# Values products ahead of the new block's query-key products at the beginning of an attention slot

## The chip, the cores and the metric

One core of a Trainium2 chip runs the whole program. The metric is the device time of one execution in microseconds (us), the median of several runs. Five engines work side by side, each through its own list of instructions in order: TensorE (PE, matrix products; its weight loads are shown apart as PEld), VectorE (DVE), ScalarE (ACT), GpSimd (POOL) and SyncE (SP, which issues most transfers). They wait for each other by semaphores.

## The reference

Two layers of an encoder run over 1024 new frames of one stream and 64 frames of a second stream that has 256 cached ones. Layer 0 has four heads of differential attention (kind A below) and eight of forgetting attention (kind B, in pairs), layer 1 has sixteen heads of banded attention (kind C, in pairs). Every layer ends with a squared-ReLU MLP. Cut to the attention:

```python
def diff_attention(q, k, v, q_pos, k_pos, lam):              # A
    s = jnp.einsum('bqhmd,bkhmd->bmhqk', q, k) * (DK_A ** -0.5)
    p = jax.nn.softmax(jnp.where(visible, s + bias, NEG_INF), axis=-1)
    w = p[:, 0] - lam * p[:, 1]
    return jnp.einsum('bhqk,bkhd->bqhd', w, v)

def forgetting_attention(q, k, v, cum_q, cum_k, ...):         # B
    s = jnp.einsum('bqhd,bkhd->bhqk', q, k) * (DK_B ** -0.5)
    p = jax.nn.softmax(jnp.where(visible, s + decay, NEG_INF), axis=-1)
    return jnp.einsum('bhqk,bkhd->bqhd', p, v)

def chunk_band_attention(q, k, v, q_pos, k_pos, table):       # C
    s = jnp.einsum('bqhd,bkhd->bhqk', q, k) * (HEAD_DIM ** -0.5)
    p = jax.nn.softmax(jnp.where(visible, s + bias, NEG_INF), axis=-1)
    return jnp.einsum('bhqk,bkhd->bqhd', p, v)
```

In A each head has two maps of scores; in B and C the two maps are the two heads of a pair. The output of A is normalised per row before the output projection.

## The kernel before

The program is a chain of sections: T0 (first projections), ATT (attention; in what follows one pass of its loop, of one A head or one pair of B or C heads, is called a head), OUT (output projection) and FF (MLP). There are 16 heads in this sense: four A, four B and eight C. In 14 of them PE computes the projections for the head that comes next, and in the last B and the last C it computes the first part of the output projection (`sec.proj` is false there).

A head treats nine blocks of 128 queries (one of them the 64 frames of the second stream) in an order from the longest to the shortest, in eleven slots, s = 0 to 10. In slot s PE runs, as written by hand in the loop over `s` and `p`:

- `scores(s)`, lines 1448 to 1460: the query-key products of block s, both maps, in three parts each (high and low halves of the operands), into PSUM banks 2 to 5;
- `outputs(s - 2)`, line 1499 in A and 1503 in B and C: the values products of the block of two slots ago, from its transposed weights PT, into bank 6;
- some projection products (line 1372; `SLOT_END` says how many by the end of each slot), and 11/20 of the way through them `turn_output(s - 3)` (line 1510, in A alone: the transpose of a finished output) and `turn(s - 1)` (line 1485: the transposes of the weights PR of the block of one slot ago, into banks 2 to 5 again). Then the rest of the projection products.

DVE's list for slot s is: for each map a pass over the scores (line 1164: adds the bias, writes PR, takes the maximum; its last part reads an accumulator into M) and the negated maximum (line 1169); then the copy of output s − 2 (line 1187 in B and C; in A line 1195, which writes ON, and its norm, line 1197); the copy of one half of the turned weights (line 1177, in B and C); the sums and the scaling of PR (lines 1204 to 1214); and copies of projections. ACT takes the exponentials (line 808), the copy of the other turned weights (line 817) and, in A, of the turned output (line 825).

The waits that matter here: both `scores(s)` and `outputs(s - 2)` wait until the turned weights of block s − 2 are copied out (tA, tD); a pass of DVE waits for the last query-key product of its map (S); `turn(s - 1)` waits until both passes over block s are done (ttr), as it writes into the banks that they read; `turn_output(s - 3)` waits until DVE's line 1195 of output s − 2 is done (oe).

Of the kernel before, what the change touches and what calls it, by code (L numbers as in the profile page):

```python
# [50 lines left out]
def slot_products(kind, s):  # L51

    p0, p1 = SLOT_END[kind][s - 1] if s else 0, SLOT_END[kind][s]
    return p0, p0 + (min(VALUES_AT, p1) if s == 0 else (p1 - p0) * 11 // 20), p1
# [29 lines left out]
def key_tiles(kind, b):  # L84

    _, k0, n, _ = block_of(kind, b)
    first = SAMPLE if b == SAMPLE else k0 // P
    return [(o, min(P, n - o), first + o // P) for o in range(0, n, P)]
# [177 lines left out]
def build_program(nc, x_in, w_in, gains_in, subg_in, bf_in, lam_in, kcache, vcache, logf_cache, alibi, rel_bias,  # L266
# [4 lines left out]
    with ctx:  # L271
# [101 lines left out]
        def wait(eng, name, value):  # L373

            if not isinstance(value, int) or value > 0:
                eng.wait_ge(sem[name], value)
# [32 lines left out]
        def turned(kind, b, m):  # L409

            tiles = key_tiles(kind, b)
            full = sum(v == P for _, v, _ in tiles)
            out = []
            if full:
                out.append((PT[:, m, 0:full, :].rearrange("p t q -> p (t q)"), both(m)[:, 0:full * P]))
            if full < len(tiles):
                out.append((PT[0:N_SAMPLE, m, full, :], both(m)[0:N_SAMPLE, full * P:(full + 1) * P]))
            return out
# [909 lines left out]
        def _(pe):  # L1328
# [38 lines left out]
            def product(bank, w, c, slot, k, m, src, tiles, lo):  # L1367

                t, p = m // 3, m % 3
                wt = (WH, WH, WL)[p][slot][:, (k + t) * P:(k + t + 1) * P]  # L1370
                xt = ct((src, lo[0], src)[p], c, t + (0, lo[1], 0)[p])
                return pe.matmul(bank[:, 0:w], wt, xt, start=m == 0, stop=m == 3 * tiles - 1, skip_group_check=False)  # L1372
# [9 lines left out]
            def weights(sec, i, u):  # L1382

                per = {"ATT": 3, "FF": 8}.get(sec.kind, 0)
                pe.wait_ge(sem["wlo"], sec.pick(i, sec.unit + u + 1, per))
# [7 lines left out]
            for sec in SECTIONS:  # L1393
# [29 lines left out]
                elif sec.kind == "ATT":  # L1423
# [3 lines left out]
                    with runs(pe, sec) as i:  # L1427
                        def emptied(k):

                            wait(pe, "tA", sec.at(i, "tA", k))  # L1430
                            wait(pe, "tD", sec.at(i, "tD", min(k, sec.per["tD"])))
# [32 lines left out]
                        def turn_values():  # L1464

                            pe.wait_ge(sem["oe"], sec.at(i, "oe"))
                            pe.wait_ge(sem["oa"], sec.at(i, "oa"))
                            pe.wait_ge(sem["evD"], sec.at(i, "evD"))
                            for t in range(8):
                                pe.transpose(ps[:, 6 + t // 4, t % 4 * P:(t % 4 + 1) * P], VT[:, t * P:(t + 1) * P], ident[:, :])  # L1470
                            pe.transpose(ps[0:N_SAMPLE, 1, 0:P], VT[:, N_PROMPT:TOK], ident[:, :]).then_inc(sem["T"], 1)

                        def turn(k):

                            if k < 8:
                                pe.wait_ge(sem["ttr"], sec.at(i, "ttr", 2 * (k + 2)))
                            else:
                                emptied(k + 1)
                            if kind == "A":
                                pe.wait_ge(sem["comb"], sec.at(i, "comb", k + 1))  # L1480
                            else:
                                pe.wait_ge(sem["sc"], sec.at(i, "sc", 2 * k + 2))
                            for m in range(1 if kind == "A" else 2):
                                for n, (o, v, _) in enumerate(key_tiles(kind, sec.order[k])):
                                    ins = pe.transpose(both(m)[0:v, n * P:(n + 1) * P], PR[:, k % 2, m, o:o + v], ident[:, :])  # L1485
                            ins.then_inc(sem["T"], 1)

                        def outputs(k):
                            emptied(k + 2)
                            wait(pe, "oe", sec.at(i, "oe", k))  # L1490
                            if kind == "A":
                                wait(pe, "oa", sec.at(i, "oa", max(k - 1, 0)))
                            if sec.order[k] == SAMPLE:
                                pe.wait_ge(sem["vc"], sec.at(i, "vc", 16))
                            tiles = key_tiles(kind, sec.order[k])
                            for n, (o, v, t) in enumerate(tiles):
                                ends = dict(start=n == 0, stop=n == len(tiles) - 1)
                                if kind == "A":
                                    ins = pe.matmul(ps[:, 6, 0:P], PT[0:v, 0, o // P, :], V[0:v, t, :], **ends)
                                    continue  # L1500
                                for m in range(2):
                                    f = slice(64 * m, 64 * m + 64)
                                    ins = pe.matmul(ps[f, 6, 0:P], V[0:v, t, f], PT[0:v, m, o // P, :], **ends)  # L1503
                            ins.then_inc(sem["pv"], 1)

                        def turn_output(k):
                            pe.wait_ge(sem["on2"], sec.at(i, "on2", k + 1))
                            wait(pe, "oa", sec.at(i, "oa", k))
                            pe.wait_ge(sem["oe"], sec.at(i, "oe", min(k + 2, 9)))
                            pe.transpose(ps[:, 6, P:2 * P], ON[:, k % 2, :], ident[:, :]).then_inc(sem["ot"], 1)  # L1510

                        for s in range(11):
                            p0, turn_at, p1 = slot_products(sec.pace, s)
                            for p in range(p0, p1 + 1):
                                if s < 9 and p == p0:
                                    scores(s)
                                if s >= 2 and p == p0:
                                    outputs(s - 2)
                                if p == turn_at:
                                    if kind == "A" and s >= 3:  # L1520
                                        turn_output(s - 3)
                                    if s == 0:
                                        turn_values()
                                    elif s < 10:
                                        turn(s - 1)
                                if p == p1:
                                    break
                                t, m = PRODUCTS[sec.pace][p]
                                if sec.proj:
                                    c, u, bank = t % 3, t // 3, 7 if t == 8 else t % 2  # L1530
                                    if m == 0:

                                        pe.wait_ge(sem["evD"], sec.at(i, "evD", {0: -2, 1: -1, 8: 0}.get(t, t - 1)))
                                        if t == 1:

                                            pe.wait_ge(sem["tA"], sec.at(i, "tA", 1))
                                        if c == 0:
                                            weights(sec, i, u)
                                else:
                                    c, u, bank = 0, t % 4, (0, 1, 7)[t % 3]  # L1540
                                    if m == 0 and t < 3:
                                        pe.wait_ge(sem["evD"], sec.at(i, "evD"))
                                    elif m == 0:
                                        pe.wait_ge(sem["evA"], sec.at(i, "evA", t - 2))
                                    if m == 0:
                                        weights(sec, i, t)
                                    if t == 0 and m % 3 == 0:
                                        o = m // 3
                                        name = "olo" if o < 7 else "o7l"
                                        pe.wait_ge(sem[name], sec.at(i, name, o + 1 if o < 7 else 1))  # L1550
                                ins = product(ps[:, bank, :], CHUNKS[c][1], c, u, 0, m, XH, KT_D, (XL, 0))
                                if m == N_MM - 1:
                                    ins.then_inc(sem["D"], 1)
# [149 lines left out]
```

## Time and profile before

| | us |
|---|---|
| median of 3 runs | 2905.43 (2904.01 to 2905.63) |
| the profiled execution | 2903.92 |
| its span, first to last instruction | 2901.9 |
| PE busy | 2812.2 |
| DVE busy | 1440.8 |
| ACT busy | 870.6 |

The span is what the rows of the trace are counted in; 2.0 us of the profiled execution lie outside it. Busy times of one engine don't add to those of another, since the engines run at the same time. Matmuls overlap each other, so the start of one to the start of the next is the time that it costs, and the time of a row that groups several ends a little later than the next row begins.

### The profile page before, as it was taken

The page shows a single profiled execution, that of the slowest core. Times are in us where ns is not written, and L with a number is a line of the kernel's source. Part 1 is how long each engine was busy: PE and PEld are TensorE (multiplying, and loading weights), DVE is VectorE, ACT ScalarE, POOL GpSimd, SP SyncE. Part 2 cuts the span into 40 slices and gives each one's busy share as a digit, 9 for nine tenths or more (in the row PEclk, how much of TensorE's full clock was granted, in tenths as well). Part 3 has the DMA queues.
Part 4 walks back from the last instruction along what each step waited for, and adds up shares of the span by engine and source line. Part 5 has one row for each costly group of instructions (what it writes and reads, how often), then busy time and mean ns, then how long its engine had stood idle before and what let it go on. Part 6 is the DMA issues. An engine that isn't in the chain of part 4 may idle for free.

```text
span 2901.9 us, 49652 instructions
## 1 busy us (share of the span) xinstructions
PE 2812.2 (97%) x18736; PEld 2695.0 (93%) x18736; DVE 1440.8 (50%) x3498; ACT 870.6 (30%) x1625; POOL 649.9 (22%) x417
## 2 busy tenths in 40 slices
PE   8999999999999999999989999999999999999996
PEld 7888888899999999999988988888999999999996
DVE  6766665557333333333486666665653333333334
ACT  5444434454111111111343434345521111111121
POOL 1111100363212121212330001015422121212123
PEclk9999999999999999999999999999999999999998
DMA  5321211332111110101141111123411111111113
GB/s 182 117 75 57 70 70 69 129 136 105 41 48 49 38 58 29 58 29 58 53 175 60 59 59 59 68 80 125 165 69 37 51 36 51 36 51 41 46 37 123
DMA packets 58717, 210.32 MB, mean 72 GB/s; under 512 B 6968, under 2 KB 16576, under 8 KB 55408
## 3 DMA queue, kind: packets, MB, share of 16 engines
q1 hardware_dynamic: 54928, 173.32, 16.7%
q0 software_dynamic: 3696, 35.73, 3.1%
q8 instruction: 61, 1.00, 0.1%
q14 instruction: 32, 0.26, 0.0%
HBM read 163.36 MB, written 51.97 MB: 74 GB/s over the span
## 4 chain that ended last, share of the span: by engine, by line
PE 83%; issue 9%; DVE 3%; POOL 2%; DMA 1%; ACT 1%; POOLq 0%; DVEq 0%; SPq 0%; ACTq 0%
PE ps L1372 72%; PE ps L1503 3%; PE ps L1485 3%; PE ps L1448 1%; POOL WL L560 1%; PE ps L1458 1%; PE ps L1460 1%; DVE ACC L992 1%; PE ps L1359 1%; DVE XL L1002 1%; POOL stats L631 1%; POOL XL L648 1%; DVE WL L1036 0%; PE ps L1352 0%; DMA XL<-o_scr 0%
## 5 line engine op out<-in xcount | busy, mean ns | idle before, releaser
L1372 PE MATMUL ps<-XH,WH 128*128 128x384 f32 (+1 forms) x3096 | 1029.3, 332 | 24.3 <-DVE WL L1036 12.4
L1372 PE MATMUL ps<-XL,WH 128*128 128x384 f32 (+1 forms) x3096 | 1032.2, 333 | 0.0
L1372 PE MATMUL ps<-XH,WL 128*128 128x384 f32 (+1 forms) x3096 | 1022.1, 330 | 0.0
L560 POOL TENSOR_TENSOR WL<-WS,WH 128x1024 fp32r<-128x1024 f32 x188 | 452.2, 2406 | 1721.9 <-ACT WH L703 1531.9
L1372 PE MATMUL ps<-U,WH 128*128 128x384 f32 (+1 forms) x3072 | 753.9, 329 | 0.0
L1372 PEld LDWEIGHTS ps<-XH,WH 128*128 128x128 f32 x3096 | 586.2, 189 | 37.6 <-issue 30.9
L1372 PEld LDWEIGHTS ps<-XL,WH 128*128 128x128 f32 x3096 | 586.3, 189 | 11.9 <-issue 11.8
L1372 PEld LDWEIGHTS ps<-XH,WL 128*128 128x128 f32 x3096 | 585.9, 189 | 5.1 <-issue 5.1
L1372 PEld LDWEIGHTS ps<-U,WH 128*128 128x128 f32 x3072 | 544.0, 188 | 0.0
L1372 PE MATMUL ps<-U,WL 128*128 128x384 f32 (+1 forms) x1536 | 504.9, 329 | 0.0
L703 ACT CAST WH<-WS 128x1024 fp32r<-128x1024 f32 x209 | 217.9, 1045 | 660.7 <-PE ps L1372 645.3
L1317 DVE TENSOR_TENSOR ACC<-ps,ACC 128x384 f32<-128x384 f32 (+1 forms) x336 | 178.3, 535 | 432.6 <-PE ps L1372 432.6
L808 ACT ACTIVATE PR<-PR,NM 128x640 f32<-128x640 f32 (+8 forms) x288 | 206.7, 718 | 337.7 <-DVE NM L1169 328.7
L1297 DVE SCALAR_TENSOR_TENSOR TU<-ps,RB 128x384 f32<-128x384 f32 (+1 forms) x192 | 102.8, 535 | 407.9 <-PE ps L1372 407.9
L1372 PEld LDWEIGHTS ps<-U,WL 128*128 128x128 f32 x1536 | 288.4, 188 | 0.0
L932 ACT ACTIVATE U<-TU 128x384 fp32r<-128x384 f32 (+1 forms) x192 | 97.6, 509 | 596.7 <-DVE TU L1297 596.7
L1164 DVE CUSTOM_DVE_ANT_0 PR<-ps,BIAS 128x640 f32<-128x640 f32 (+8 forms) x288 | 196.2, 681 | 70.1 <-issue 68.4
L1177 DVE COPY PT<-ps 128x640 f32<-128x640 f32 (+7 forms) x120 | 73.8, 623 | 196.0 <-PE ps L1485 195.7
L1485 PE MATMUL ps<-ident,PR 128*128 128x128 f32 (+1 forms) x996 | 134.2, 275 | 1.3 <-DVE M L1164 1.3
L817 ACT COPY PT<-ps 128x640 f32<-128x640 f32 (+8 forms) x160 | 85.1, 542 | 156.4 <-PE ps L1485 156.1
L1485 PEld LDWEIGHTS ps<-ident,PR 128*128 128x128 f32 (+1 forms) x996 | 115.9, 141 | 8.2 <-DVE M L1164 3.3
L1503 PE MATMUL ps<-PT,V 128*64 128x128 f32 (+1 forms) x1680 | 117.3, 280 | 2.5 <-ACT PT L817 2.5
(124 smaller groups left out, 2168.7 us busy)
## 6 DMA issues: line engine op xcount, KB each, us to landing
WS<-w_in SPq DMA_DIRECT2D x209, 512.0 KB, 4.5
k_out<-KT SPq DMA_DIRECT2D x16, 672.0 KB, 3.0
x_scr<-XRES POOLq DMA_DIRECT2D x6, 1536.0 KB, 5.4
XRES<-x_scr POOLq DMA_DIRECT2D x6, 1536.0 KB, 7.9
v_out<-VT SPq DMA_DIRECT2D x16, 544.0 KB, 4.9
o_scr<-OT SPq DMA_DIRECT2D x14, 544.0 KB, 2.7
BIAS<-nc_scr SPq DMA_DIRECT2D x8, 672.0 KB, 4.9
toep_scr<-rel_scr SPq DMA_DIRECT2D x1, 5120.0 KB, 23.3
```

Source lines behind the costliest of these rows:

```text
L560: pool.tensor_tensor(WL[u][:, :], WS[STAGE[u]][:, :], WH[u][:, :].bitcast(f32), ALU.subtract)\
L703: act.copy(WH[u][:, :], WS[st][:, :]).then_inc(sem["whi"], 1)
L808: act.activation(PR[:, s % 2, m, 0:n], PR[:, s % 2, m, 0:n], ACT.Exp, bias=NM[:, q:q + 1], accum_out=L[:, q:q + 1]).then_inc(sem["ex"], 1)
L817: ins = act.copy(dst, src)
L932: act.activation(ct(U, c, u), TU[:, t % 2, 0:w], ACT.Square).then_inc(sem["uhi"], 1)
L1164: dve.tensor_tensor_reduce(out=PR[:, s % 2, m, 0:n].rearrange("p (b w) -> p b w", b=nb), in0=ps[:, 2 + 2 * m:2 + 2 * m + nb, 0:n // nb], i ...
L1177: ins = dve.tensor_copy(dst, src)
L1297: dve.scalar_tensor_tensor(out=TU[:, t % 2, 0:w], in0=ps[:, t % 6, 0:w], scalar=0.0, in1=RB[:, o:o + w], op0=ALU.max, op1=ALU.mult).then_i ...
L1317: dve.tensor_tensor(acc, ps[:, v % 6, 0:w], acc, ALU.add).then_inc(sem["evD"], 1)
L1372: return pe.matmul(bank[:, 0:w], wt, xt, start=m == 0, stop=m == 3 * tiles - 1, skip_group_check=False)
L1485: ins = pe.transpose(both(m)[0:v, n * P:(n + 1) * P], PR[:, k % 2, m, o:o + v], ident[:, :])
L1503: ins = pe.matmul(ps[f, 6, 0:P], V[0:v, t, f], PT[0:v, m, o // P, :], **ends)
```

## The change

In the loop over the slots the call of `outputs(s - 2)` comes ahead of that of `scores(s)`. Both still stand at the slot's beginning, ahead of its projection products. Slots 0 and 1 have no `outputs`, slots 9 and 10 no `scores`, so slots 2 to 8 change, in all 16 heads.

```diff
                         for s in range(11):
                             p0, turn_at, p1 = slot_products(sec.pace, s)
                             for p in range(p0, p1 + 1):
+                                if s >= 2 and p == p0:
+                                    outputs(s - 2)
                                 if s < 9 and p == p0:
                                     scores(s)
-                                if s >= 2 and p == p0:
-                                    outputs(s - 2)
                                 if p == turn_at:
```

The lists of DVE, ACT, POOL and SP are the same in both programs. On PE, slot 3 of a C head reads as follows before; the row counts are those of the program, and the trace shows two matmuls for each of the values products.

```order
L376 REGISTER_ALU [waits s_ttr]
L376 REGISTER_ALU [waits s_tA]
L1448 MATMUL ps<-Kh,Qh 128x320 [waits s_tD]
L1448 MATMUL ps<-Kh,Qh 128x320
L1458 MATMUL ps<-Kl,Qh 128x320 x2
L1460 MATMUL ps<-Kh,Ql 128x320 x2
L1448 MATMUL ps<-Kh,Qh 128x320 x2
L1458 MATMUL ps<-Kl,Qh 128x320 x2
L1460 MATMUL ps<-Kh,Ql 128x320 x2
L376 REGISTER_ALU [waits s_tD,s_tA]
L1503 MATMUL ps<-PT,V 64x128 [waits s_oe]
L1503 MATMUL ps<-PT,V 64x128 x9
```

And the same place on PE in the changed program:

```order
L376 REGISTER_ALU [waits s_tA]
L376 REGISTER_ALU [waits s_tD]
L1503 MATMUL ps<-PT,V 64x128 [waits s_oe]
L1503 MATMUL ps<-PT,V 64x128 x9
L1448 MATMUL ps<-Kh,Qh 128x320 [waits s_tD,s_tA,s_ttr]
L1448 MATMUL ps<-Kh,Qh 128x320
L1458 MATMUL ps<-Kl,Qh 128x320 x2
L1460 MATMUL ps<-Kh,Ql 128x320 x2
L1448 MATMUL ps<-Kh,Qh 128x320 x2
L1458 MATMUL ps<-Kl,Qh 128x320 x2
L1460 MATMUL ps<-Kh,Ql 128x320 x2
```

The values products stand ahead of the query-key products, and the wait for the copied-out transposes goes with whichever comes first. The projection products and the turn behind them stand as they did.

Slot 3 of an A head on DVE, the same in both programs (an ISA row is a pass of line 1164 and its accumulator read, or the norm of line 1197):

```order
L1162 MEMSET stats 128x1 [waits s_S]
L1164 ISA PR,M<-ps,BIAS 128x640
L1164 ISA M 128x1
L1169 TENSOR_SCALAR NM<-M 128x1 [waits s_ttr]
L1161 REGISTER_ALU
L1162 MEMSET stats 128x1 [waits s_S]
L1164 ISA PR,M<-ps,BIAS 128x640
L1164 ISA M 128x1
L1169 TENSOR_SCALAR NM<-M 128x1 [waits s_ttr]
L1195 TENSOR_SCALAR ON<-ps,RI 128x128 [waits s_ri,s_ot,s_pv]
```

Here nothing moved: the copy of the output, which waits for the values products (pv), stands behind both passes, which wait for the query-key products (S).

## Rows read from the trace of the kernel before

**Rows 1.** The page: the span, and busy time of each engine.

```profile
span 2901.9 us, 49652 instructions
...
PE 2812.2 (97%) x18736; PEld 2695.0 (93%) x18736; DVE 1440.8 (50%) x3498; ACT 870.6 (30%) x1625; POOL 649.9 (22%) x417
```

**Rows 2.** Busy time by window, one C head: start:end, length, engines, clock, DMA.

```profile
1643.00:1705.00 62.00, 62.00 (x500) 55.82 (x501) 38.60 (x135) 24.75 (x53) 6.83 (x4) 1.00 0.19 67
```

**Rows 3.** Timeline (start, length in us), C head, slot 3.

```profile
1600.55 1.31 PE L1503 MATMUL ps<-PT,V 128*64 128x128 f32 x20
1600.66 0.82 DVE L1164 CUSTOM_DVE_ANT_0 PR<-ps,BIAS 128x640 f32<-128x640 f32 x1
...
1601.79 0.41 PE L1372 MATMUL ps<-XL,WH 128*128 128x320 f32 x1
...
1602.44 0.08 DVE L1164 DVE_READ_ACCUMULATOR2_ANT M<- 128x1 f32 x1
...
1603.24 1.25 PE L1485 MATMUL ps<-ident,PR 128*128 128x128 f32 x10
```

**Rows 4.** Timeline, last C head, slot 8: a turn that waits.

```profile
2011.81 0.08 DVE L1164 DVE_READ_ACCUMULATOR2_ANT M<- 128x1 f32 x1
...
2011.95 1.31 PE L1485 MATMUL ps<-ident,PR 128*128 128x128 f32 x10 [1.26 <-DVE M L1164]
```

**Rows 5.** Timeline, C head, slot 4.

```profile
1608.54 0.08 DVE L1164 DVE_READ_ACCUMULATOR2_ANT M<- 128x1 f32 x1
...
1609.85 1.25 PE L1485 MATMUL ps<-ident,PR 128*128 128x128 f32 x10
```

**Rows 6.** Timeline, A head, slot 2.

```profile
221.13 2.05 PE L1499 MATMUL ps<-V,PT 128*128 128x128 f32 x16
...
223.29 0.08 DVE L1164 DVE_READ_ACCUMULATOR2_ANT M<- 128x1 f32 x1
...
224.93 0.49 PE L1485 MATMUL ps<-ident,PR 128*128 128x128 f32 x3
```

**Rows 7.** Timeline, A head, slot 3.

```profile
230.71 0.35 DVE L1195 TENSOR_SCALAR ON<-ps,RI 128x128 f32<-128x128 f32 x1
...
232.21 0.27 PE L1510 MATMUL ps<-ident,ON 128*128 128x128 f32 x1
...
232.32 0.38 PE L1485 MATMUL ps<-ident,PR 128*128 128x128 f32 x2
```

**Rows 8.** Timeline, A head, slot 6.

```profile
246.53 1.16 PE L1499 MATMUL ps<-V,PT 128*128 128x128 f32 x8
...
247.86 0.35 DVE L1195 TENSOR_SCALAR ON<-ps,RI 128x128 f32<-128x128 f32 x1
...
248.55 0.27 PE L1510 MATMUL ps<-ident,ON 128*128 128x128 f32 x1
```

**Rows 9.** Timeline, A head, slot 7.

```profile
253.56 0.35 DVE L1195 TENSOR_SCALAR ON<-ps,RI 128x128 f32<-128x128 f32 x1
...
254.05 0.30 PE L1510 MATMUL ps<-ident,ON 128*128 128x128 f32 x1 [1.16 <-DVE ON L1195]
...
254.30 0.41 PE L1485 MATMUL ps<-ident,PR 128*128 128x128 f32 x2
```

**Rows 10.** Timeline, B head, slot 2.

```profile
425.64 1.97 PE L1503 MATMUL ps<-PT,V 128*64 128x128 f32 x32
...
427.80 0.08 DVE L1164 DVE_READ_ACCUMULATOR2_ANT M<- 128x1 f32 x1
...
429.54 0.71 PE L1485 MATMUL ps<-ident,PR 128*128 128x128 f32 x5
```

**Rows 11.** PE by window in A heads: start:end, length, PE busy, clock, DMA.

```profile
252.00:254.00 2.00, 0.90 (x6) 1.00 0.00 0
...
272.00:274.00 2.00, 2.00 (x12) 0.50 0.78 313
274.00:276.00 2.00, 2.00 (x11) 0.67 1.00 394
```

## The prediction

> **What bounds the kernel now.** TensorE (PE) is busy for 97% of the span [rows 1], so I did not look for a busier engine but for the instructions that PE waits for inside the attention heads, where the change acts. A window over one head of kind C has PE busy in all of its 62.00 us at the full clock, and VectorE (DVE) in 38.60 [rows 2]: nothing is lost there today, and DVE has a third of its time free. So a change of order can gain next to nothing in such a head. It can lose, if it makes PE wait for something that is now just in time. I therefore read the timeline of single slots, and measured at each turn (the transposes of the block before, line 1485) how long ago the thing that it waits for was done.
>
> The rows of slot 3 of a C head show the pattern [rows 3]. The values products (line 1503, 20 matmuls) begin at 1600.55, right behind the query-key products, and the next projection product begins at 1601.79: they hold PE for 1.24 us. DVE's first bias-and-maximum pass (line 1164) begins at 1600.66, so it starts as soon as the query-key products are through; it was waiting for them. Its second pass ends, with its accumulator read, at 1602.52. The turn begins at 1603.24. The turn waits for that second pass (semaphore ttr in `turn`), since both use the same banks. The pass is done 0.72 us before the turn needs it; I call this the slack. How late a turn is behind the pass when it really waits is seen at the end of the layer: pass done at 2011.89, turn at 2011.95, PE idle 1.26 before [rows 4]. So a bound turn comes 0.06 us behind the pass.
>
> **The change part by part.** Nothing is added or removed: per slot the same query-key products, values products and three changes of matmul form on PE (products to queries-keys to values to products before; products to values to queries-keys to products now; in A two of them in either order). DVE, ScalarE (ACT), GpSimd and the DMA queues keep their order. Two things move.
>
> First, the values products now start earlier by the length of the query-key products. They wait for the copied-out transposes (tA, tD), and so did the query-key products in their place, so PE waits no earlier than before. What this releases, the copy of the output on DVE (lines 1187, 1195), stands in DVE's queue behind both passes of the same slot. So the earlier finish reaches nobody: gain 0.
>
> Second, the query-key products of slots 2 to 8 end later by the length of the values products, and both passes, being bound by them, end later by as much. PE reaches the turn at the same time as before, since the sum of its work ahead is the same. It then waits for (length of the values products) + 0.06 − (slack), where that is positive. Behind it stand the transposes and all later products of the slot; nothing on PE can step ahead. What follows a turn (the copies of the transposes, the scaling, the projections' copies) hangs on the turn, and moves with it. ACT's exponentials end about a transposing group after the second pass, so they don't come between. The wait is therefore lost, slot by slot.
>
> *Kind C, 7 heads.* Slot 3: 1.24 + 0.06 − 0.72 = 0.58 us [rows 3, 4]. Slot 2 has blocks of the same 640 keys and the same 20 matmuls, so I take the same 0.58. In slot 4 DVE's passes are shorter (512 keys): done 1608.62, turn 1609.85, slack 1.23, wait 0.07 [rows 5]. In slots 5 to 8 the passes and the values products both shrink with their blocks, and I take 0. A turn that waited also pays the weight load that was hidden before: 10 transposes take 1.31 us after a wait and 1.25 without [rows 3, 4], 0.06 for each of two slots. Together 1.35 us a head, 9.4 for seven.
>
> *Kind A, 4 heads.* The values products are full tiles: a group of 16 takes 2.05 us and one of 8 takes 1.16 [rows 6, 8], so 0.111 each, and the five slots 2 to 6 hold 16, 14, 12, 10 and 8 of them: 1.78, 1.55, 1.33, 1.11, 0.89. In slot 2 the pass is done at 223.37 and the turn comes at 224.93: slack 1.56, wait 0.28 [rows 6]. From slot 3 on an output's transpose (line 1510) stands ahead of the turn and waits for DVE's line 1195, which comes only behind the second pass. In slot 3 line 1195 is done at 231.06 and line 1510 starts at 232.21, slack 1.15 [rows 7]; in slot 6 it is done at 248.21 against 248.55, slack 0.34 [rows 8]. Where it is bound today, in slot 7, it comes 0.14 behind line 1195 (253.91 and 254.05), and the turn 0.25 behind that, against 0.11 in slot 3 [rows 7, 9]. So slot 3 waits 1.55 + 0.14 − 1.15 = 0.54 and slot 6 waits 0.89 + 0.14 − 0.34 = 0.69; for the two between I take the mean, 0.62 each. That is 2.47; with 0.14 more for each of the four (0.56), 0.28 and 0.06 for slot 2, and 0.1 for slots 7 and 8 (in slot 7 DVE is late for another reason and the delay is mostly hidden), a head pays 3.5 us, four pay 13.9.
>
> *Kind B, 3 heads.* Slot 2: 32 matmuls in 1.97 us, less the 0.07 by which such a row overlaps the next product (1.31 against 1.24 in C), are 1.90; slack from 427.88 to 429.54 is 1.66; wait 0.30 [rows 3, 10]. In slots 3 to 7 the values products shrink by four matmuls from slot to slot and the passes with them, and I take a wait of 0.1 each. That makes 0.8 a head, 2.4 in all.
>
> *The two last heads* (`sec.proj` false) have another pace, and PE waits there for transfers and GpSimd in places. I bound them by nothing (all hidden) and by 7 us (two heads at A's price), and take 4, the middle, since some of their turns come right behind the pass already.
>
> Sum: 13.9 + 9.4 + 2.4 + 4 = 29.7 us. The profiled execution took 2903.92 us, so it would take 2933.6; the median shown is 1.5 us above it, so **2935 us**.
>
> The one price that no row shows is the direct step from values to query-key products in B and C (half-width columns to half-height rows). The known steps lie between no pause (projection to transposes) and about 0.1 us. I take 0.1, as with the other steps, so the count of three is kept; with none, the passes end 0.1 earlier and the sum falls by some 7 us (seven slots in ten heads). The Trainium skill, "TensorEngine Tiling (Array Packing)", Key Properties, says that a change of tiling mode drains TensorE. By it the new step costs what the others do and the sum stays; no run here shows this step.
>
> **The rivals.** (a) *The waits shake the clock.* At the end of an A head, where PE waits several times in a row, the next window of 2 us is at a granted clock of 0.50 and the one behind at 0.67 [rows 11], that is 1.2 GHz for most of it: 1.0 + 0.7 = 1.7 us lost. If each of the 16 new waits in slots 3 to 6 of A caused one such fall: 16 × 1.7 = 27 more, 2962. Against it: the wait of 1.16 us in slot 7 [rows 9] stands in a window at 1.00 [rows 11]. The Trainium skill, "TensorE: Matmul & The Clock Gate", in its section on a second failure mode, says that a PE which idles briefly between groups of matmuls often enough swings between both levels; the trace agrees only at the heads' ends.
>
> (b) *The shift is hidden.* If DVE were late with its passes anyway, they would not move with the query-key products: then 2905, no change. That holds in slot 7 of A alone; in the other slots the first pass starts within 0.1 us of the end of its products.
>
> (c) *Faster.* Line 1510 is bound today by line 1195 in slot 7 of A. If the earlier values products brought line 1195 forward, slot 7 would get back its wait of 1.16 us in each A head [rows 9], and B and C would lose nothing if their passes were read first: 2905 − 4.6 = 2901. It decides at DVE's order: line 1195 would have to come ahead of the passes, and it doesn't.
>
> (d) *Not what it says.* The order of the compiled program shows the move in every slot from 2 to 8 and in nothing else, so I give it nothing of its own.
>
> **How the numbers follow.** Forecast 0.87; clock 0.06; hidden 0.04; faster 0.03. The range: if all shifts were 0.2 us smaller (no pause at the new step, a shorter one at the first), A would pay 2.3 a head, C 0.9, B 0.1, and with nothing for the last heads the sum is 9.2 + 6.3 + 0.3 = 15.8, or 2921; with all 0.2 larger A pays 4.7, C 2.0, B 2.0, and with 7 for the last heads it is 18.8 + 14 + 6 + 7 = 46, or 2951. That span leaves out the three rivals. A measurement of this kernel can tell some 0.2% (6 us) from no change; even the low end is beyond it. Faster 0.03, same 0.05, slower 0.92.
>
> **What would show it.** In the profile after, the first pass in slot 3 of C should begin some 1.2 us further from the slot's start, the turn 0.06 behind the second pass's end, with PE idle about 0.6 named after line 1164; in A line 1510 should wait for line 1195 in slots 3 to 7. The waits of PE for lines 1164 and 1195 should add up to some 25 us more. A C head should be 1.35 us longer, an A head 3.5, the dense stages equal. It would be wrong if the turns still came without idle time, or if the windows of the heads showed a lower clock.

## The result, and the profile after

| | before | after |
|---|---|---|
| median of 4 runs, us | 2904.72 (2902.82 to 2905.63) | 2936.03 (2935.24 to 2937.53) |
| the profiled execution | 2903.92 | 2935.33 |
| its span | 2901.9 | 2933.3 |

The changed kernel takes 1.0108 times as long as the one before (95% interval 1.0094 to 1.0122), 31.3 us more. The forecast was 2935, 30 more.

The page of the changed kernel: its span and the busy times, to be set beside [rows 1], and the share of each engine in the chain of work that ended last.

```profile
span 2933.3 us, 49669 instructions
...
PE 2827.0 (96%) x18736; PEld 2696.0 (92%) x18736; DVE 1440.3 (49%) x3498; ACT 868.5 (30%) x1625; POOL 649.2 (22%) x417
...
PE 79%; issue 12%; DVE 4%; POOL 2%; DMA 1%; ACT 1%; POOLq 0%; DVEq 0%; SPq 0%; ACTq 0%
```

PE has as many matmuls as before and DVE as many instructions, and DVE, ACT and POOL are as busy as they were. PE's 14.8 us more are no more work. A group of matmuls that begins after a pause shows its first weight load openly (10 transposes take 1.31 instead of 1.25), and the last matmul before a pause is drawn out to its own end (0.31) instead of to the start of the next (0.15). So a loss of this kind lies partly in "busy" and only partly in "waits".

The view of PE's waits (us in total, times, longest), first before, then after; the lines that belong to the attention's transposes:

```profile
PE ps L1510 <- DVE ON L1195: 7.1, 8, 1.2
PE ps L1510 <- DVE ON L1234: 6.1, 4, 1.5
...
PE ps L1485 <- DVE M L1164: 1.3, 1, 1.3
```

```profile
PE ps L1510 <- DVE ON L1195: 14.1, 24, 1.3
...
PE ps L1485 <- DVE M L1164: 11.6, 28, 1.2
...
PE ps L1510 <- DVE ON L1234: 6.1, 4, 1.5
```

Two waits grew by much: the output's transpose for DVE's line 1195 (8 to 24 times) and the turn for DVE's passes (1 to 28 times), together 17.3 us more. The only other wait that grew by more than 0.1 us is that of the last two heads' products for ACT's line 847, from 1.4 to 2.7. Most of the rest is what the paragraph above says: at each of the 43 new waits some 0.15 us of the pause stand as the drawn-out end of a matmul, and many turns wait less than that and are in no list at all.

One C head of the changed kernel by window, to be set beside [rows 2]: start:end, length, then PE, PEld, DVE, ACT, POOL with their counts, clock, DMA.

```profile
1666.00:1730.00 64.00, 63.04 (x502) 55.84 (x501) 38.61 (x135) 24.68 (x53) 7.07 (x4) 1.00 0.18 66
```

The clock is 1.00 as before. Each engine does the same work, in more time. Slot 3 of that head on PE and DVE (start, length), to be set beside [rows 3]:

```profile
1685.88 1.31 PE L1503 MATMUL ps<-PT,V 128*64 128x128 f32 x20
...
1687.12 0.41 PE L1448 MATMUL ps<-Kh,Qh 64*128 64x320 f32 x2
...
1687.96 0.31 PE L1460 MATMUL ps<-Kh,Ql 64*128 64x320 f32 x2
...
1688.31 0.82 DVE L1164 CUSTOM_DVE_ANT_0 PR<-ps,BIAS 128x640 f32<-128x640 f32 x1 [1.23 <-issue]
...
1689.47 0.34 PE L1372 MATMUL ps<-XH,WH 128*128 128x384 f32 x1
...
1690.09 0.08 DVE L1164 DVE_READ_ACCUMULATOR2_ANT M<- 128x1 f32 x1
...
1690.31 1.31 PE L1485 MATMUL ps<-ident,PR 128*128 128x128 f32 x10 [0.50 <-DVE M L1164]
```

The values products hold PE for 1.24 us (1685.88 to 1687.12), the query-key products follow, and DVE, which sat idle for 1.23, begins its first pass 2.43 us after the slot's start; before it was 1.19, from the first query-key product to the pass of [rows 3]:

```profile
1599.47 0.41 PE L1448 MATMUL ps<-Kh,Qh 64*128 64x320 f32 x2
```

The second pass is done at 1690.17, and the turn comes at 1690.31. Before, it had been done for 0.72 us when PE got there [rows 3]; now PE waits. Its last product ahead of the turn begins at 1689.47 and is drawn to 1689.81, so of the 0.84 us from there to the turn only 0.50 are named as a wait.

Slot 6 of an A head, to be set beside [rows 8]: here the output's transpose stands ahead of the turn.

```profile
256.32 1.05 PE L1499 MATMUL ps<-V,PT 128*128 128x128 f32 x8
...
257.96 0.42 DVE L1164 CUSTOM_DVE_ANT_0 PR<-ps,BIAS 128x256 f32<-128x256 f32 x1 [1.34 <-issue]
...
259.18 0.35 DVE L1195 TENSOR_SCALAR ON<-ps,RI 128x128 f32<-128x128 f32 x1
...
259.58 0.33 PE L1510 MATMUL ps<-ident,ON 128*128 128x128 f32 x1 [0.43 <-DVE ON L1195]
...
259.78 0.52 PE L1485 MATMUL ps<-ident,PR 128*128 128x128 f32 x3
```

The values products, whose result line 1195 copies, begin with the slot. The copy still comes 2.86 us later (256.32 to 259.18), because DVE takes both passes first. The output's transpose starts right when the copy ends.

Where the time lies, by kind of head, from the first PE instruction of slot 1 to the first of slot 10:

| | before | after | more | heads | together | forecast |
|---|---|---|---|---|---|---|
| A | 52.03 | 55.45 | 3.43 | 4 | 13.7 | 13.9 |
| B | 56.50 | 57.82 | 1.32 | 3 | 4.0 | 2.4 |
| C | 52.16 | 53.87 | 1.70 | 7 | 11.9 | 9.4 |
| last B, last C | 65.93, 64.11 | 68.12, 64.78 | 2.2, 0.7 | 2 | 2.9 | 4 |

The differences are taken before rounding; their sum is 32.4. The spans differ by 31.4: the first head begins 0.4 us earlier than before, and what lies behind slot 10 of the last C head takes 1.3 less. So the heads hold the whole difference, and a little comes back elsewhere. The last two heads vary by themselves: in the eight profiles of this document in which nothing changes in them, the last B takes 65.8 to 67.5 us and the last C 63.9 to 64.5. In the three that have the change there, it is 68.0 to 69.6 and 64.8 to 65.2. The means differ by 2.0 and 0.7, so most of the 2.9 holds.

### The profile page after: what moved, and what is told of

Its sections match the earlier page's. It is cut to its first block, busy times and chain, and to the rows that moved or that the text cites. A ratio compares the mean times of both kernels' runs of the same rounds, so it can differ in the third digit from the quotient of the medians.

```text
span 2933.3 us, 49669 instructions
## 1 busy us (share of the span) xinstructions
PE 2827.0 (96%) x18736; PEld 2696.0 (92%) x18736; DVE 1440.3 (49%) x3498; ACT 868.5 (30%) x1625; POOL 649.2 (22%) x417
## 4 chain that ended last, share of the span: by engine, by line
PE 79%; issue 12%; DVE 4%; POOL 2%; DMA 1%; ACT 1%; POOLq 0%; DVEq 0%; SPq 0%; ACTq 0%
PE ps L1372 69%; PE ps L1485 3%; PE ps L1503 3%; PE ps L1448 1%; POOL WL L560 1%; DVE PR L1164 1%; PE ps L1458 1%; DVE ACC L992 1%; PE ps L1460 1%; PE ps L1359 1%; DVE XL L1002 1%; POOL stats L631 1%; POOL XL L648 0%; DVE WL L1036 0%; PE ps L1352 0%
## 5 line engine op out<-in xcount | busy, mean ns | idle before, releaser
L1300 DVE TENSOR_TENSOR TS<-TU 128x384 f32<-128x384 f32 (+1 forms) x192 | 113.8, 593 | 6.6
```

Source lines behind the costliest of these rows:

```text
L1300: dve.tensor_tensor(TS[:, t % 2, 0:w], TU[:, t % 2, 0:w], TU[:, t % 2, 0:w], ALU.mult).then_inc(sem["um"], 1)
```

## The experiments

The theory: PE loses because DVE's passes move behind the values products while the turn stays where it was. The rival: it is the new order at the slot's beginning itself (the direct step from values to query-key products, or PE's clock shaken by it) that costs.

**Both calls later, in the old order.** The query-key products stay ahead of the values products, but up to seven projection products come ahead of both, so DVE's passes move back by 1.0 to 1.2 us (1.24 in slot 3 of C in the changed kernel, 1.0 to 1.9 in slots 2 to 6 of A), with every step between kinds of matmuls as before.

```diff
+late = p0 + (min(7, turn_at - p0 - 1) if 2 <= s < 9 and sec.proj else 0)
-if s < 9 and p == p0:
+if s < 9 and p == late:
     scores(s)
-if s >= 2 and p == p0:
+if s >= 2 and p == late:
     outputs(s - 2)
```

> The old order of the two, but in slots 2 to 8 of the 14 heads with projections both come behind up to seven projection products of the slot instead of ahead of them, so that the query-key products end 1.0 to 1.2 us later than before while the turn keeps its place among PE's products. No step from values to query-key products exists here. Theory (a late pass of DVE makes the turn and the output's transpose wait): by the slacks of the trace of before, about 1.4 us in a C head, 3.2 in an A head, 0.6 in a B head, so 10 + 13 + 2 = 25 us more than before, 2929, between 20 and 31. Rival (the new order of steps on PE costs, by the direct step or by the waits and register instructions at the slot's beginning): nothing changes there, 2905, at most 3 us more.

Measured: 2932.42 us, 1.0092 (1.0076 to 1.0107) times the kernel before. The same two waits grow as in the changed kernel:

```profile
PE ps L1510 <- DVE ON L1195: 15.3, 24, 1.4
...
PE ps L1485 <- DVE M L1164: 5.9, 18, 1.2
```

An A head takes 55.43 us, a C head 53.66. (The A heads are the second to the fourth here, and below where it says so. In the first one the clock falls in this profile and not in those of the two kernels, and it takes 57.70; see the last section.) The loss is there without the new order, so the delay of the passes is enough for it.

**The new order where the passes are early enough.** In the seven C heads that have projections, and there only in slots 5 to 8, where the prediction put the wait at nothing.

```diff
+ahead = kind == "C" and sec.proj and s >= 5
+if s >= 2 and p == p0 and ahead:
+    outputs(s - 2)
 if s < 9 and p == p0:
     scores(s)
-if s >= 2 and p == p0:
+if s >= 2 and p == p0 and not ahead:
     outputs(s - 2)
```

> The change in slots 5 to 8 of the seven C heads with projections alone, where the slack of the turn (0.94 to 1.49 us) covers the values products (0.59 to 1.24). These are 28 of the 112 changed places, all with the direct step from values to query-key products. Theory: the turns don't wait, 0 to 1 us, 2905. Rival (steps): a quarter of the 31 us, 8 us, 2913.

Measured: 2904.48 us, 1.0001 (0.9992 to 1.0010). 28 slots carry the new order and cost nothing that can be measured (0.10 us a head in the trace, most of it in slot 7, whose turn is bound in this profile too). So the rival falls: the order itself, its direct step included, is free where DVE has slack.

**The new order in A alone** (`ahead = kind == "A"` in the same edit).

> The change in the four A heads alone. Theory: 3.45 us a head as in the trace after, 14 us, 2919. Rival (steps): the A heads hold 28 of the 112 changed places, and in A there are two changes of form in either order: 0 to 8 us.

Measured: 2918.44 us, 1.0044 (1.0030 to 1.0058), 14.0 us more than before. A heads take 55.5 us (second to fourth; the first 57.85) and B and C heads what they took before (56.50 and 52.16), so the table's parts can be added.

**The turn later.** If the wait is the loss, giving the passes more time ahead of the turn must win back a part of it. In all heads with projections the turn moves from 11/20 to 13/20 of the slot's projection products, in the changed kernel and, as a control, in the kernel before.

```diff
-    return p0, p0 + (min(VALUES_AT, p1) if s == 0 else (p1 - p0) * 11 // 20), p1
+    return p0, p0 + (min(VALUES_AT, p1) if s == 0 else (p1 - p0) * (11 if kind == "last" else 13) // 20), p1
```

> The changed kernel, with the turn (and the output's transpose ahead of it) at 13/20 instead of 11/20 of the slot's projection products in the heads with projections, so one or two products (about 0.3 us) later. Theory: each wait shrinks by what the turn was moved: about 0.8 us back in a C head, 1.6 in an A head, 0.6 in a B head, 5.6 + 6.4 + 1.8 = 14 us, 2922, if the copies of the turned weights are still done by the next slot's beginning. Rival (steps): 2936, unchanged.

> Control for the later turn: the kernel before with the turn at 13/20 instead of 11/20 of the slot's projection products in the heads with projections. Theory: its turns have slack already and PE loses nothing there, so 2904, within 3 us; what the changed kernel got back by the same step then belongs to its waits. Rival (steps, or that a later turn is good in itself): the same 13 us as in the changed kernel, 2891.

Measured: the changed kernel with it 2922.95 us (1.0060, 1.0046 to 1.0074), 13 us less than without; the kernel before with it 2903.99 (1.0005, 0.9996 to 1.0014). The same edit that is worth 13 us to the changed kernel is worth nothing in sum in the kernel before: an A head gets 0.47 us shorter in its slots 1 to 9, where slot 7 waits today [rows 9], and 0.35 longer in slot 10. That the forecast of 14 was met in the changed kernel is partly luck. Its heads with projections give back 17.7 us in slots 1 to 9 (1.87 an A head, 1.25 a B head, 0.92 a C head), and the heads' ends take 4.6 of them again: slot 10 of A is longer by 0.35, and the clock falls at all four ends instead of three. The waits in the changed kernel with it:

```profile
PE ps L1510 <- DVE ON L1195: 7.5, 9, 1.2
...
PE ps L1485 <- DVE M L1164: 4.8, 14, 1.3
```

The output's transpose is nearly back at the 8 waits of before.

**The turn ahead of the output's transpose.** In A the output's transpose waits for DVE's line 1195, which is later than the passes that the turn needs. In the changed kernel both change places, on PE and on ACT, which copies both out.

```diff
 if p == turn_at:
-    if kind == "A" and s >= 3:
-        turn_output(s - 3)
     ...
     turn(s - 1)
+    if kind == "A" and s >= 3:
+        turn_output(s - 3)
```

> The changed kernel, with the turn ahead of the output's transpose in the A heads, on PE and in ScalarE's copies. Theory: in slots 3 to 6 of A it is the output's transpose that waits (for the copy of the output behind both passes of DVE); the turn itself waits for the second pass alone, which is done 0.6 us earlier. With the transposes of the turn (0.3 to 0.7 us) ahead of it the output's transpose waits 0.6 us less a slot, so about 2 us come back in each A head, 8 us, 2928. Rival (steps): 2936, unchanged, as no step at a slot's beginning differs.

Measured: 2924.97 us (1.0077, 1.0064 to 1.0091), 10 us less than the changed kernel when each is set against its own runs of the kernel before, where 8 were expected. The A heads give 7.5 (53.58 us each instead of 55.45); the other 3 lie outside the slots 1 to 9, at the heads' ends, where the clock falls once instead of three times (below). The waits:

```profile
PE ps L1485 <- DVE M L1164: 16.0, 32, 1.2
...
PE ps L1510 <- DVE ON L1195: 2.6, 5, 0.6
```

The wait changes its name from line 1195 to line 1164 and gets shorter: which of DVE's results PE asks for first is worth 1.9 us in an A head.

**The same idea on the kernel before**: if the output's transpose waits in slot 7 of A today [rows 9], let it come three projection products behind the turn (`if p == turn_at + 3 and kind == "A" and s >= 3: turn_output(s - 3)`, with ACT's two copies exchanged).

> A try for a faster kernel: the order of before, with the output's transpose of A three projection products behind the turn, and ScalarE's copy of it behind that of the turned weights. Theory: the wait of 1.16 us in slot 7 of each A head shrinks by the two or three transposes and three products now ahead of it (0.7 us), 3 us in all, 2902, a change at the edge of what can be told; what slot 10 gains at its first transpose it waits at its last. Rival: the copy of the output comes later on ScalarE and keeps bank 6 busy, 0 to 4 us slower.

Measured: 2909.24 us (1.0014, 1.0005 to 1.0023), slower, where faster was expected. Slot 7 gained some 0.7 us in each A head, as forecast. But slot 10 lost 0.5, and the last wait of the head, for line 1234, grew from 1.5 to 1.9 us. At the heads' ends the clock then fell for longer. PE at the end of an A head there, by window of 2 us (columns as in [rows 2]):

```profile
271.00:273.00 2.00, 1.32 (x8) 1.07 (x8) 1.35 (x3) 0.32 (x1) 1.73 (x2) 1.00 0.00 0
273.00:275.00 2.00, 0.47 (x1) 0.18 (x1) 1.61 (x2) 0.22 (x1) 1.13 (x1) 0.69 0.00 0
275.00:277.00 2.00, 1.98 (x10) 1.62 (x12) 0.00 (x0) 1.98 (x3) 0.84 (x1) 0.50 0.52 207
277.00:279.00 2.00, 2.00 (x10) 1.35 (x6) 1.02 (x2) 0.38 (x1) 1.53 (x1) 0.50 1.04 416
279.00:281.00 2.00, 2.00 (x12) 1.90 (x12) 1.77 (x7) 1.37 (x3) 0.00 (x0) 0.60 1.04 272
```

PE is busy for 0.47 of 2 us, then the granted clock is 0.50 (1.2 GHz) for longer than in [rows 11]. Slot 0 of the four heads that follow an A head took 8.84, 8.90, 9.82 and 9.97 us against 8.82, 7.32, 8.82 and 9.03 before, 3.5 us more. With 2.0 for slot 10 that is 5.5 lost against 2.7 won. Another 2.2 us lie ahead of slot 2 of the first head: it begins 0.8 later, and its slots 0 and 1 take 1.4 more, with the granted clock down to 0.50 there. The eleven runs follow the clock: the two with the mean granted clock of before (0.987) took 2903.14 and 2903.73 us, the three at 0.983 took 2910.96 to 2912.09. So what this edit lost, it lost mostly through the clock.

**Work moved to the head's end.** The loss at the end of an A head can be attacked by itself: ten of the projection products of slot 9 go to slot 10, between its waits, in the kernel before.

```diff
-SLOT_END = {"A": [26, 52, 76, 96, 114, 130, 144, 158, 174, 194, 216],
+SLOT_END = {"A": [26, 52, 76, 96, 114, 130, 144, 158, 174, 184, 216],
```

> A try for a faster kernel from the waits that stand in A heads in both versions: the order of before, with ten of the twenty projection products of slot 9 of the A heads put into slot 10, where PE waits 0.6 us and 1.5 us for an output's transpose. Theory: the 2.1 us of each head are filled, 4 x 2.1 = 8 us, 2896; where the clock falls behind such a wait (1.5 us, at three of four ends of A heads in the trace of before), up to 4.5 us more. Rival: slot 9's own copies then come too late for slot 10 and the wait moves there, 2904.

Measured: 2897.47 us, 0.9972 (0.9961 to 0.9983): faster than both kernels. The waits for line 1234 shrink:

```profile
PE ps L1510 <- DVE ON L1234: 3.2, 4, 0.8
```

and the window in which the next head begins stays at the full clock, where [rows 11] has 0.50:

```profile
270.00:272.00 2.00, 2.00 (x15) 1.48 (x16) 0.43 (x2) 1.98 (x2) 1.17 (x1) 1.00 0.69 276
```

Slot 0 of the next A heads took 7.28 to 7.31 us, and of the B head behind them 7.48. So the forecast of 8 us came out near, but for another reason than the one it was built on. The two waits shrink by 0.9 us an A head and not by 2.1. An A head (second to fourth) gives 0.85, 1.08 less in slots 1 to 9 and 0.23 more in slot 10, which is 3.4 for four. Another 4.6 are the clock, in slot 0 of the heads behind them. The profiled execution took 2900.78, the longest of the seven: in its first A head the clock falls and takes 2.5 us.

**Both of the last two**, with the output's transpose late only in slots up to 8.

> e9 together with the output's transpose three products behind the turn in slots 3 to 8 of A alone (slots 9 and 10 as before, save that slot 9 turns first). Theory: 0.7 us more a head, 3 us below e9, 2893. Rival: no better than e9.

Measured: 2897.61 us, 0.9973 (0.9962 to 0.9983). The A heads are 0.44 us shorter than with the edit of the head's end alone (50.51 against 50.95, second to fourth), but in the median nothing of these 1.8 us is seen. It is as fast as the version before it, not faster.

## Why the prediction was right, point by point

**The mechanism held at each step.** The first pass in slot 3 of C moved by 1.24 us, the length of the values products; DVE's order kept line 1195 behind the passes; the turns and, in A, the output's transposes wait; the clock stays at 1.00 in slots 2 to 8 of the heads; the 902 us between the last B head and the first C head are unchanged within 0.3. The waits named after lines 1164 and 1195 were to grow by some 25 us and grew by 17.3, for the reason given above: a list of pauses leaves out a part of each. That the total came within 1.6 us of the sum of 29.7 is partly luck: the heads with projections lost 29.6 where 25.7 were forecast, the last two 2.9 where 4 were, and 1.3 came back behind the last head, where nothing was forecast.

**C: 1.70 a head instead of 1.35.** Slots 2, 3 and 4 are longer by 0.69, 0.71 and 0.21; forecast were 0.64, 0.64 and 0.07. **B: 1.32 instead of 0.8.** Slots 2 to 7 are longer by 0.42, 0.12, 0.24, 0.17, 0.23 and 0.14; forecast were 0.30 and five times 0.1. The mis-sized term is the same in both: how long after the pass a bound turn starts. The prediction took 0.06 from the last C head [rows 4]. In the heads that run in a loop it is 0.13 to 0.14, as in the slot of C above (1690.17 to 1690.31) and in slot 2 of B:

```profile
444.36 0.08 DVE L1164 DVE_READ_ACCUMULATOR2_ANT M<- 128x1 f32 x1
...
444.57 1.63 PE L1485 MATMUL ps<-ident,PR 128*128 128x128 f32 x13 [0.20 <-DVE M L1164]
```

In the middle B head all turns of slots 2 to 7 stand at 0.13 or 0.14 behind their pass: all six are bound, and six times 0.08 is 0.5, the whole miss in B. In C three bound turns give 0.24 of the 0.35; the rest is mostly the weight load of the turn in slot 4 (0.06) and 0.07 in slot 7. The trace of the kernel before had the row that would have told it, in slot 1 of a B head, where no idle time is named but the turn is bound all the same:

```profile
420.10 0.08 DVE L1164 DVE_READ_ACCUMULATOR2_ANT M<- 128x1 f32 x1
...
420.32 1.96 PE L1485 MATMUL ps<-ident,PR 128*128 128x128 f32 x16
```

The pass is done at 420.18, the turn begins 0.14 later.

**A: 3.43 a head against 3.5, but by two errors that cancel.** The output's transposes of slots 3 to 6 come 0.57, 0.67, 0.63 and 0.70 later (forecast 0.54, 0.62, 0.62, 0.69), and the turn behind each adds hardly more: these slots are longer by 0.60, 0.69, 0.65 and 0.72, in all 2.66, where 0.14 more for each had made 3.03. Slots 7 and 8, put at 0.1 together, lost 0.16 and 0.27. In slot 8 the output's transpose, 0.56 behind its copy before, now starts 0.15 behind it and is bound, which the prediction didn't look at. Slot 2 lost 0.43 (forecast 0.34). Slot 1 is 0.10 shorter, because in A the step from projections to values products is the shorter one: the first values product begins 0.15 to 0.18 us behind the last projection product, the first query-key product 0.24 to 0.27. With the values products first, the longer step stands behind the slot's start and no longer ahead of it. That moves 0.09 us out of slot 1 and into slot 8, where it is part of the 0.27.

**The last two heads: 2.9 against 4**, inside their bounds of 0 and 7. The last B pays 2.2, the last C 0.7, by these two profiles.

**The step that no row showed** was taken at what the known steps cost, and that was right: in slots 5 to 8 of C, where nothing waits, the time from the slot's start to the turn differs by −0.03 to 0.00 us from before. The Trainium skill, "TensorEngine Tiling (Array Packing)", Key Properties, says that a change of tiling mode drains TensorE; the trace agrees in so far as three changes cost the same in either order.

**The rivals.** (a), the clock, fell: no window of 2 us in slots 2 to 8, where the new waits are, is below 1.00 in any head, and the mean granted clock is 0.988 in both profiles. (b), hidden, holds where it was put, in slot 7 of A: its wait went from 1.16 to 1.33 us only. The prediction said that it holds there alone. In slots 5 and 8 of the last two heads it held too: there the first pass began 0.9 to 3.5 us behind the end of its products before, which fits the small price of these heads.

```profile
264.88 0.35 DVE L1195 TENSOR_SCALAR ON<-ps,RI 128x128 f32<-128x128 f32 x1
...
265.38 0.30 PE L1510 MATMUL ps<-ident,ON 128*128 128x128 f32 x1 [1.33 <-DVE ON L1195]
```

(c), faster, fell at the point that was named as deciding: line 1195 still comes behind the passes.

## What to carry to other kernels

When two pieces of work on the engine that bounds are exchanged, ask of each which engine it sets going and when the bounding engine wants the answer: the piece whose answer is wanted sooner goes first. The price is then slot by slot (what is moved ahead) minus (the slack that the trace shows), plus the delay of a bound wait, and that delay must be read on a wait of the same form. Idle time that a profile names is less than what a wait costs, so compare the starts of the same instruction instead.

## What the runs showed of the hardware

**A bound wait has two prices, by the instruction that carries it.** In the heads of the loop the program has the wait for the passes on a register instruction of PE's list ahead of the turn; in the last heads the first transpose itself carries it. The list of the changed program, C head of the loop, then the last B head:

```
L1476 REGISTER_ALU
L1482 REGISTER_ALU [waits s_ttr]
L1485 MATMUL ps<-ident,PR 128x128 [waits s_sc]
...
L1485 MATMUL ps<-ident,PR 128x128 [waits s_sc,s_ttr]
```

All 21 turns of the loop heads that are listed as waiting for the passes start 0.13 or 0.14 us behind them, all 7 of the last heads 0.06. In the trace the 21 have a register instruction ahead of the turn that waits for ttr, and in the 7 the turn's own weight load waits for it. Slot 1 of an A head has the second form inside the loop, and there the turn starts 0.06 behind its pass in all four heads. A's output's transposes split in the same way. In slots 3 to 6 the transpose itself waits for line 1195 alone, and the 16 start 0.05 or 0.06 behind it, as in slot 6 above (259.53 to 259.58). In slots 7 to 10 the trace has a semaphore instruction (EVENT_SEMAPHORE, line 1509) ahead of the transpose that waits for line 1195, and the 8 that are listed start 0.15 behind. The last transpose of slot 10 waits for line 1234 by itself again, and the 4 start 0.06 behind. The forms differ in nothing else that I see, but no run changed the form alone, so the cause is read from the lists and the trace and not shown by an experiment. The Trainium skill, "Perfetto Trace Analysis", Per-engine timelines, in those of a sequencer-only instruction and of a TensorE instruction, has the first wait in the sequencer, before the next instruction is fetched, and the second in a queue behind it; the trace agrees with that order of the two prices.

**The clock at the end of an A head falls or doesn't, with the same waits ahead of it.** Two ends in the changed kernel, PE's last two waits of the head and the windows in which the next one begins:

```profile
208.02 0.30 PE L1510 MATMUL ps<-ident,ON 128*128 128x128 f32 x1 [0.62 <-DVE ON L1195]
...
211.30 0.33 PE L1510 MATMUL ps<-ident,ON 128*128 128x128 f32 x1 [1.52 <-DVE ON L1234]
```

```profile
213.00:215.00 2.00, 2.00 (x12) 1.51 (x9) 1.15 (x3) 1.27 (x1) 1.95 (x1) 0.61 1.03 409
215.00:217.00 2.00, 2.00 (x12) 1.88 (x10) 1.63 (x7) 1.51 (x3) 0.42 (x1) 0.53 1.02 357
```

```profile
279.14 0.30 PE L1510 MATMUL ps<-ident,ON 128*128 128x128 f32 x1 [0.61 <-DVE ON L1195]
...
282.42 0.33 PE L1510 MATMUL ps<-ident,ON 128*128 128x128 f32 x1 [1.51 <-DVE ON L1234]
```

```profile
284.00:286.00 2.00, 2.00 (x17) 1.58 (x14) 1.16 (x3) 1.37 (x2) 1.84 (x1) 1.00 1.03 411
```

The waits agree within 0.01 us, and yet the clock falls to 0.53 behind the first and stays at 1.00 behind the second; slot 0 takes 8.86 us there and 7.28 here. In both profiles three of the four ends fall (not the same ones), some 1.5 us each; with the head's end filled, none does in the two profiles that have it. Of this kernel's time that part changes without a change of the waits, and 3 of the 10 us of one experiment came from it. The first A head has such a fall too, in its slots 0 and 1: in six of the eleven profiles, those of the first three experiments and the last three, and not in those of the two kernels, though none of these six edits changes slots 0 and 1. There it costs 1.4 to 2.8 us, and no run shows what decides it. The waits of 0.2 to 1.3 us in slots 2 to 8, with busy stretches between, never brought the clock down. The Trainium skill, "TensorE: Matmul & The Clock Gate", tells in its section on a second failure mode of a PE that swings between both levels when it idles briefly often enough; here 43 brief waits more did not make one fall more in the attention heads.
